# Last attention: V projected from gained x, with the norm's root applied to its rows when they are copied out

**Profile.** One profiled execution on the slowest core, in us unless ns is written; L12 is line 12 of the kernel. 1 busy time (PEld: TensorE's weight loads), 2 busy tenths in 40 slices (PEclk: granted clock), 3 DMA queues, 4 the chain that ended last, 5 costly groups with the idle time before them and its releaser, 6 DMA issues.

```text
span 2612.3 us, 32547 instructions
## 1 busy us (share of the span) xinstructions
PE 2511.1 (96%) x11718; PEld 2014.3 (77%) x11718; DVE 1112.6 (43%) x1475; ACT 617.7 (24%) x1164; POOL 1591.1 (61%) x1376
## 2 busy tenths in 40 slices
PE   7999788999999998999999999999998998999998
PEld 2777466888888886778888888888887787888886
DVE  4333765446333214586433323333213675533312
ACT  3221532111211102273211101111002564211100
POOL 1523135666666675555666676666776764666675
PEclk8999899999999999999999999999999998999999
DMA  6411442233332332201332333333333221333332
GB/s 232 139 35 57 173 155 75 96 96 97 97 96 96 97 104 81 68 9 49 107 96 96 97 105 104 97 96 96 98 105 100 83 67 41 97 96 96 96 105 80
DMA packets 68929, 249.07 MB, mean 95 GB/s; under 512 B 7536, under 2 KB 10096, under 8 KB 68208
## 3 DMA queue, kind: packets, MB, share of 16 engines
q1 hardware_dynamic: 63936, 232.81, 28.0%
q10 hardware_dynamic: 4912, 15.16, 1.6%
HBM read 245.85 MB, written 2.10 MB: 95 GB/s over the span
## 4 chain that ended last, share of the span: by engine, by line
PE 91%; DVE 5%; ACT 2%; issue 1%; POOL 1%; DMA 1%; SPq 0%; ACTq 0%; DVEq 0%; POOLq 0%
PE pb L445 71%; PE pb L951 3%; PE pb L894 2%; PE pb L679 1%; PE pb L832 1%; PE pb L619 1%; PE pb L937 1%; PE pb L486 1%; DVE tiny L1527 1%; PE pb L592 1%; PE pb L550 1%; PE pb L814 1%; DVE ar L1405 1%; PE pb L798 1%; PE pb L922 1%
## 5 line engine op out<-in xcount | busy, mean ns | idle before, releaser
L445 PE MATMUL pb<-ar,w_hi 128*128 128x512 f32 x5472 | 1699.0, 392 | 10.1 <-DVE ar L1402 5.0
L445 PEld LDWEIGHTS pb<-ar,w_hi 128*128 128x128 f32 x5472 | 1025.6, 188 | 240.2 <-issue 14.2
L445 PE MATMUL pb<-ar,w_lo 128*128 128x512 f32 x2736 | 1066.6, 390 | 0.0
L324 POOL TENSOR_TENSOR w_lo<-raw,w_hi 128x1024 fp32r<-128x1024 f32 x395 | 984.7, 2493 | 33.0
L445 PEld LDWEIGHTS pb<-ar,w_lo 128*128 128x128 f32 x2736 | 514.7, 188 | 108.1
L320 POOL TENSOR_TENSOR still<-still 128x1 f32<-128x1 f32 x395 | 79.7, 202 | 819.1 <-PE pb L445 596.5
L321 POOL TENSOR_SCALAR w_hi<-raw 128x1024 fp32r<-128x1024 f32 x395 | 422.0, 1068 | 0.0
L1664 DVE TENSOR_TENSOR tb<-pb,nb 128x512 f32<-128x512 f32 x88 | 60.9, 692 | 400.8 <-PE pb L445 400.8
L1585 DVE SCALAR_TENSOR_TENSOR x<-pb,x 128x512 f32<-128x512 f32 x48 | 36.5, 759 | 379.6 <-PE pb L445 377.4
L1670 DVE TENSOR_TENSOR ar<-tb,ar 128x512 f32 x88 | 154.8, 1759 | 92.4 <-ACT ar L1197 92.4
L1197 ACT ACTIVATE ar<-tb 128x512 f32 x88 | 55.7, 633 | 512.9 <-DVE tb L1667 512.9
(11 more groups left out here) (209 smaller groups left out, 2290.3 us busy)
## 6 DMA issues: line engine op xcount, KB each, us to landing
raw<-wstream SPq DMA_DIRECT2D x444, 512.0 KB, 3.5
x<-xt ACTq DMA_DIRECT2D x2, 2048.0 KB, 9.1
tb<-dft ACTq DMA_DIRECT2D x1, 2048.0 KB, 10.3
out<-x ACTq DMA_DIRECT2D x8, 256.0 KB, 2.2
rt<-nbias ACTq DMA_DIRECT2D x4, 384.0 KB, 3.2
nb<-nbias ACTq DMA_DIRECT2D x4, 384.0 KB, 3.3
tb<-ctxt ACTq DMA_DIRECT2D x1, 1024.0 KB, 13.4
rt<-rope ACTq DMA_DIRECT2D x1, 1024.0 KB, 5.0
```

What stands on the lines that cost most here:

```text
L324: pool.tensor_tensor(w_lo[:, n % SPLIT, :], raw[:, j, :], w_hi[:, n % SPLIT, :].bitcast(F32), ALU.subtract).then_inc(s_split, 1)
L445: mm = pe.matmul(pb[:, bank, :], W[a][:, n % SPLIT, k * P:(k + 1) * P], rhs(b, k0 + k), start=(first and k == 0 and i == 0), stop=(last an ...
```

**Old kernel.**

| what | value |
|---|---|
| time, median of 3 runs | 2612.46 us (2610.63 to 2613.07) |
| the profiled execution: its own time | 2614.07 us |
| the profiled execution: its span | 2612.3 us |
| TensorE (PE) busy | 2511.1 us, 96% of the span |
| GpSimd (POOL) busy | 1591.1 us, 61% |
| VectorE (DVE) busy | 1112.6 us, 43% |
| ScalarE (ACT) busy | 617.7 us, 24% |
| chain that ended last | PE 91%, DVE 5%, ACT 2%, issue, POOL and DMA 1% each |
| mean granted TensorE clock | 0.984 of full speed |

**Computes.**

```python
def rms_norm_2(x, g):
    xf = x.astype(jnp.float32)
    y = xf * lax.rsqrt(jnp.mean(xf * xf, axis=-1, keepdims=True) + EPS)
    return (y * g.astype(jnp.float32)).astype(x.dtype)
...
    # layer 1
    x = x + 0.5 * swiglu(h, ffn1_w_gate[layer], ffn1_w_up[layer], ffn1_w_down[layer])
    h = rms_norm_2(x, mix_norm[layer])
    x = x + odd_mixer(h, odd_w_qkv[i], c_rel_bias[i], odd_w_out[i], rows)
...
def odd_mixer(h, w_qkv, rel_bias, w_out, rows):
    q, k, v = jnp.split(h @ w_qkv, 3, axis=-1)
    ...
    return neighbourhood_attention(q, k, v, rel_bias, rows) @ w_out
```

**Patch.** Between ffn2 and V's projection a second form of the norm is written. Each x tile, once updated, is also split into H, times the norm's weights and in column order (norm "n6x"; one copy on ScalarE, one subtraction on VectorE). V's first half starts on H without a root. In its k-tile 3 TensorE makes the sum of squares, and four products with one column that give the same sums with the tokens on the partitions; ScalarE makes both roots. The complete normalized tiles now go to another area, O_H, which Q's and K's projections read. V's rows take the root as a scale for each partition when ScalarE and VectorE copy them out, the first half's ahead of tile 6 of the norm. GpSimd's wait for the norm moves behind the first three splits of the Q and K weights. Areas of the attention move to make room.

```diff
--- before.py
+++ after.py
@@ -156,10 +156,11 @@
         Y2 = [area(22528 + 4096 * s, KT, TOK) for s in range(2)]
 
         O_VY = [area(8192 + 4608 * s, 9, TOK) for s in range(2)]
-        O_QK = [[[area(17408 + 2048 * b + 1024 * w + 512 * s, 1, TOK)[:, 0, :] for s in range(2)]
+        O_QK = [[[area(2048 * b + 1024 * w + 512 * s, 1, TOK)[:, 0, :] for s in range(2)]
                  for w in range(2)] for b in range(2)]
 
-        O_PT = [[area(21504 + 4096 * side + 2048 * s, 4, TOK) for s in range(2)] for side in range(2)]
+        O_PT = [[area((4096, 25600)[side] + 2048 * s, 4, TOK) for s in range(2)] for side in range(2)]
+        O_H = [area(17408 + 4096 * s, KT, TOK) for s in range(2)]
         O_P = [tb[:, :, :].rearrange("p a b -> p (a b)")[:, 3 * P * i:3 * P * (i + 1)] for i in range(10)]
 
         def bias_buffer(hp):
@@ -225,13 +226,14 @@
         s_fold = sem("fold_matrix_written")
         s_zero = sem("band_corners_zeroed")
         s_lam = sem("lambda_exp")
+        s_accp, s_csum, s_rcol = sem("n6_sums_by_column"), sem("n6_column_sums"), sem("n6_column_roots")
         at = {n: sem("attn_" + n) for n in ("s", "mx", "e", "r", "p0", "p", "t", "hi", "lo", "o", "ob", "osq", "oss",
                                             "oln", "ors", "y", "yhi", "ylo")}
         bt = {n: sem("attn2_" + n) for n in ("s", "mx", "e", "sink", "r", "p", "t", "hi", "lo", "o", "yhi", "ylo")}
         ct = {n: sem("attn3_" + n) for n in ("s", "mx", "e", "p", "t", "hi", "lo", "o", "yhi", "ylo", "qk_hi", "bm", "r")}
         ht = {n: sem("conv_" + n) for n in ("s", "yhi", "ylo")}
         ft = {n: sem("ffn_" + n) for n in ("s", "a", "ahi", "alo")}
-        NORMS = ["n0", "n0c", "n1", "n2", "n3", "n4", "n5", "n6", "n7", "n8"]
+        NORMS = ["n0", "n0c", "n1", "n2", "n3", "n4", "n5", "n6x", "n6", "n7", "n8"]
         ns = {n: sem(f"norm_{n}") for n in ("sq", "acc", "ss", "ln", "rs", "t", "hi", "lo")}
         s_out = sem("stored")
 
@@ -247,15 +249,19 @@
         FFN_NEXT = {"ffn0": "n3", "ffn1": "n5", "ffn2": "n6", "ffn3": "n8"}
         FFN_NUM = {"ffn0": 0, "ffn1": 1, "ffn2": 2, "ffn3": 3}
 
-        LATER = {"n2": ("ffn1_g", 0), "n4": ("ffn2_g", 0), "n5": ("ffn1_g", 8), "n7": ("ffn2_g", 8)}
+        LATER = {"n2": ("ffn1_g", 0), "n4": ("ffn2_g", 0), "n5": ("ffn1_g", 8), "n6x": ("mix_g", 8), "n7": ("ffn2_g", 8)}
 
         def norm0(norm, what):
 
             def of(k):
+                if k == "n6x":
+                    return KT if what in ("hi", "lo") else 0
                 if what in ("ss", "ln", "rs"):
                     return 1
                 return 0 if (what == "t" and k in LATER) else KT
             return sum(of(k) for k in NORMS[:NORMS.index(norm)])
+
+        accp, rcol = nb[:, 0, :], tiny[:, 52:56]
 
         block = ctx.enter_context(nc.Block())
 
@@ -407,9 +413,9 @@
                     continue
                 if seg == "odd2_qk":
                     pool.wait_ge(s_ld["nmask"], 16)
-                    pool.wait_ge(ns["lo"], norm0("n6", "lo") + KT)
                     for i in range(3):
                         split(g0 + i, n0 + i)
+                    pool.wait_ge(ns["lo"], norm0("n6", "lo") + KT)
                     for w in range(32):
                         bias_mask(w)
                         i = 3 if w == 0 else (w + 7) // 2
@@ -758,7 +764,7 @@
                             pe.wait_ge(ft["alo"], JT * i + min(8 * c + 8, JT))
                             group(m, n0 + 44 + 3 * m + c, lambda b, k: A_FFN[b][:, k, :], None, t * 12,
                                   kn=min(8, JT - 8 * c), k0=8 * c, first=(c == 0), last=(c == 2))
-                if FFN_NEXT[name] not in LATER:
+                if FFN_NEXT[name] in ("n3", "n8"):
                     sum_squares(FFN_NEXT[name])
 
             ffn("ffn0")
@@ -882,13 +888,23 @@
 
             for half in range(2):
                 pe.wait_ge(s_ev, TILE0["odd2_v"])
+                if half == 1:
+                    pe.wait_ge(ns["rs"], norm0("n6", "rs") + 1)
+                    pe.wait_ge(s_rcol, 2)
                 for i in range(4):
                     n = SPL0["odd2_v"] + 4 * half + i
                     arrived(n)
                     for kk in range(2):
                         k = 2 * i + kk
                         if half == 0:
-                            pe.wait_ge(ns["lo"], norm0("n6", "lo") + k + 1)
+                            pe.wait_ge(ns["lo"], norm0("n6x", "lo") + k + 1)
+                            if k == 3:
+                                sum_squares("n6")
+                                pe.wait_ge(s_accp, 1)
+                                for t in range(4):
+                                    mm = pe.matmul(pb[:, 6, t:t + 1], accp[:, t * P:(t + 1) * P], ones[:, 0:1],
+                                                   start=True, stop=True)
+                                mm.then_inc(s_csum, 1)
                         for t in range(4):
                             for q, (a, b) in enumerate(PASSES):
                                 mm = pe.matmul(pb[:, 4 * half + t, :], H[a][:, k, t * P:(t + 1) * P],
@@ -946,9 +962,11 @@
 
                     pe.wait_ge(s_ev, TILE0["odd2_qk"] + (m - 1 if m > 1 else -4))
                     arrived(SPL0["odd2_qk"] + m)
+                    if m == 0:
+                        pe.wait_ge(ns["lo"], norm0("n6", "lo") + KT)
                 for k in (2 * piece, 2 * piece + 1):
                     for i, (a, b) in enumerate(PASSES):
-                        mm = pe.matmul(pb[:, m % 2, :], W[a][:, m % SPLIT, k * P:(k + 1) * P], H[b][:, k, :],
+                        mm = pe.matmul(pb[:, m % 2, :], W[a][:, m % SPLIT, k * P:(k + 1) * P], O_H[b][:, k, :],
                                        start=(k == 0 and i == 0), stop=(k == KT - 1 and i == 2))
                 if piece == 3:
                     mm.then_inc(s_group, 1)
@@ -1151,6 +1169,9 @@
             def next_norm(norm, m, evacuated):
 
                 act.wait_ge(s_ev, evacuated)
+                if norm == "n6":
+                    act.activation(col_order(H[0][:, m, :]), by_column(x[:, m, :]), ACT.Copy,
+                                   scale=vcol("mix_g", 8 + m)).then_inc(ns["hi"], 1)
                 if norm in LATER:
                     gain, i = LATER[norm]
                     scale = vec[:, VEC[gain] + i + m:VEC[gain] + i + m + 1] if isinstance(m, int) else \
@@ -1168,7 +1189,9 @@
                     act.wait_ge(ns["t"], norm0(norm, "t") + k + 1)
                     dst, src = H[0][:, k, :], tb[:, k % 2, :]
                     if permute:
-                        dst, src = col_order(dst), by_column(src)
+                        dst, src = col_order(O_H[0][:, k, :]), by_column(src)
+                    if permute and k == 6:
+                        v_rows_hi(0)
                     if shift is None:
                         act.activation(dst, src, ACT.Copy).then_inc(ns["hi"], 1)
                     else:
@@ -1267,15 +1290,23 @@
                 .then_inc(s_ld["nmask"], 16)
             ffn("ffn1")
             ffn("ffn2")
+            def v_rows_hi(half):
+
+                act.wait_ge(s_group, SPL0["odd2_v"] + 4 * half + 4)
+                for t in range(4):
+                    act.activation(O_VY[0][:, 4 * half + 1:4 * half + 5, t * P:(t + 1) * P],
+                                   pb[:, 4 * half + t, :].rearrange("p (a b) -> p a b", a=4), ACT.Copy,
+                                   scale=rcol[:, t:t + 1]).then_inc(s_vhi, 1)
+
+            act.wait_ge(s_csum, 1)
+            act.activation(tiny[:, 48:52], pb[:, 6, 0:4], ACT.Ln, scale=1.0 / D, bias=eps_col).then_inc(s_rcol, 1)
+            act.wait_ge(s_rcol, 1)
+            act.activation(rcol, tiny[:, 48:52], ACT.Exp, scale=-0.5).then_inc(s_rcol, 1)
+            act.wait_ge(s_rcol, 2)
             hi_tiles("n6", permute=True)
 
 
-            for half in range(2):
-                for t in range(4):
-                    act.wait_ge(s_group, SPL0["odd2_v"] + 4 * half + 4)
-                    act.activation(O_VY[0][:, 4 * half + 1:4 * half + 5, t * P:(t + 1) * P],
-                                   pb[:, 4 * half + t, :].rearrange("p (a b) -> p a b", a=4), ACT.Copy)\
-                        .then_inc(s_vhi, 1)
+            v_rows_hi(1)
 
             def load_bias(hp):
                 act.dma_start(bias_buffer(hp).rearrange("p (h c) -> p h c", h=2),
@@ -1590,6 +1621,12 @@
                     if m == 0 and seg == "even_out":
                         dve.wait_ge(s_ld["x2"], 16)
                     update(norm, m, bank0 + m % 4, scale(m), permute)
+                    if norm == "n6":
+                        dve.wait_ge(ns["hi"], norm0("n6x", "hi") + m + 1)
+                        dve.wait_ge(s_ev, tile0 + m + 1)
+                        dve.scalar_tensor_tensor(col_order(H[1][:, m, :]), by_column(x[:, m, :]), vcol("mix_g", 8 + m),
+                                                 col_order(H[0][:, m, :].bitcast(F32)), ALU.mult, ALU.subtract)\
```

(23 more changed lines are left out.)

**Estimate beforehand.** The prediction took TensorE to bound the kernel, standing still only between stages. Its terms, 7.0 + 1.9 - 1.14 - 1.0, summed to 6.8 us less, for 2605.7 us with a range of 2603.0 to 2609.5.

**Outcome.** About level: a run takes 0.27% less time than it did.

The changed kernel took 2608.05 us (median of 10 runs, 2603.17 to 2609.93), the kernel before 2614.43 us beside it (2610.63 to 2618.41): a ratio of 0.9973, with a 95% interval of 0.9965 to 0.9982, or 4.7 to 9.2 us of gain. The two medians alone differ by 6.38 us. The profiled execution has a span of 2605.9 us against 2612.3, at the same mean clock of 0.984.

The account below looks back on a forecast made before the run.

Parts of the forecast that it names:

- The time: Whole kernel: 6.8 us less, giving 2605.7 us; faster by over 0.2% was given 0.72.
- TensorE's gap: Between the SwiGLU's last update of x and V's projection: TensorE's wait shrinks from 7.8 to about 0.8 us, 7.0 gained.
- The clock: At V's start: with so short a gap the granted clock stays up instead of 0.54, 1.9 us gained.
- The work moved into V's stage: Inside V's projection: the sum of squares costs 1.14 us and the four new small products an estimated 1.0 us.
- The complete norm off the path: On VectorE during V: about 17 us, ending near 1998, ahead of Q's and K's start near 2010, so costing nothing.
- The way to the other side: SwiGLU's eight last tiles: strided subtractions of 1.34 us slow GpSimd's splits, costing 10.7 us, about 2616.4; no separate chance given.

**Why the prediction was right, and where a term of it was off.**

**The cause of the gain.** V's projection used to wait for the squares of the last x tile, the root and the first normalized tile; now it starts right after the last update, on tiles that were split long before, and the sum of squares is made in the middle of its work. From that update to the projection of Q and K the kernel takes 46.39 us instead of 53.22, 6.83 us less; the forecast was 6.8. With the sum of squares moved back ahead of V's first tile, and all else as changed, the kernel took 2613.79 us, 0.9997 of the kernel before: the whole gain hangs on that order.

**The time (forecast 2605.7 us, measured 2608.05).** The forecast took its 6.8 us from 2612.46 us, the median of 3 runs; 10 runs of the kernel before gave 2614.43, and that is 1.97 of the 2.35 us by which the forecast was low. The medians differ by 6.38 us.

**TensorE's gap (forecast 7.0 us).** From the start of the last update to V's first product it was 7.76 us and is 0.74: 7.02 us. Right.

**The clock (forecast 1.9 us, measured 1.46).** In the old gap TensorE was idle for 2.2 us, made the sum of squares, and was idle for 4.5 us; the granted clock fell in the second idle time and rose again with V's first products. The rows of the kernel before (window, us, busy time of PE, PEld, DVE, ACT, POOL, granted PE clock, DMA share, GB/s):

```profile
1963.00:1966.00 3.00, 0.83 (x3) 0.30 (x2) 1.38 (x2) 0.63 (x1) 2.51 (x4) 1.00 0.54 167
1966.00:1969.00 3.00, 0.70 (x2) 0.00 (x0) 0.88 (x2) 1.40 (x3) 1.73 (x1) 0.80 0.07 20
1969.00:1971.00 2.00, 0.00 (x0) 0.00 (x0) 1.51 (x2) 1.96 (x2) 0.00 (x0) 0.50 0.72 248
...
1974.00:1975.00 1.00, 1.00 (x5) 0.81 (x4) 0.96 (x2) 0.76 (x1) 0.00 (x0) 0.68 0.00 0
1975.00:1976.00 1.00, 1.00 (x6) 0.82 (x5) 1.00 (x2) 0.58 (x1) 0.00 (x0) 1.00 0.00 0
```

The 0.80 and the 0.68 are means over a change: the clock was 1.2 GHz when V started at 1971.21, and 2.4 GHz by 1975 us. The Trainium skill's page "TensorE: Matmul & The Clock Gate", section "What's actually happening", names these two levels, the lower one after idle time; this trace agrees. Useless products in the gap of the old kernel kept the clock at 1.00 and shortened V from 45.46 to 43.80 us with its start unchanged, so the clock alone was worth 1.66 us and tile waits nothing. The term was mis-sized because V was priced at the pace of Q's and K's products, 16.32 / 72 = 0.227 us each, or 43.5 us. At full clock V took 43.80 us in one piece, and 44.00 us in the changed kernel, where the small products cut it in two; that the cut is what costs the 0.20 us was not isolated, nor why even 43.80 is above 43.5.

**The work moved into V's stage (forecast 1.14 + 1.0 us, measured 0.86 + 0.79).** The first price was read where the sum of squares followed 2.2 us of idle time, and the second, for the four column products, rested on no row. Both were 0.2 to 0.3 us too high, 0.49 together, and the clock term was 0.44 too high on the other side. That the sum came out at 6.8 against 6.83 us is luck: these two errors cancelled. The price depends on where the products stand: between V's products at full clock 0.86 and 0.79 us, but 2.05 and 1.50 us when made after 5.3 us of waiting, at a clock of 0.50.

**The complete norm off the path (forecast: about 17 us, ending near 1998).** The conclusion held, the size didn't: its sixteen VectorE operations took 26.8 us, and it ended at 2005.4 us, 5.1 us ahead of Q's and K's first product. The price came from a stretch in which GpSimd mostly waited for a free weight buffer (until 1978.72 us, its row below). Now V's first half frees weight buffers at that time, so GpSimd splits weights during the norm. In the VectorE timeline of the kernel before (start, us, operation), two tiles while GpSimd waits:

```profile
1971.77 1.06 DVE L1402 TENSOR_TENSOR ar<-tb,ar 128x512 fp32r<-128x512 f32 x1
1972.86 0.75 DVE L1396 SCALAR_TENSOR_TENSOR tb<-x,vec,nb 128x512 f32<-128x512 f32 x1
1973.53 1.06 DVE L1402 TENSOR_TENSOR ar<-tb,ar 128x512 fp32r<-128x512 f32 x1
```

```profile
1978.72 0.30 POOL L320 TENSOR_TENSOR still<-still 128x1 f32<-128x1 f32 x1 [10.99 <-PE pb L894]
```

and in the changed kernel, VectorE's rows and then GpSimd's:

```profile
1980.25 3.20 DVE L1433 TENSOR_TENSOR ar<-tb,ar 128x512 fp32r<-128x512 f32 x1
...
1986.04 2.72 DVE L1427 SCALAR_TENSOR_TENSOR tb<-x,vec,nb 128x512 f32<-128x512 f32 x1
...
2002.58 2.85 DVE L1433 TENSOR_TENSOR ar<-tb,ar 128x512 fp32r<-128x512 f32 x2
```

```profile
1979.87 2.71 POOL L330 TENSOR_TENSOR w_lo<-raw,w_hi 128x1024 fp32r<-128x1024 f32 x1
...
1985.23 2.98 POOL L330 TENSOR_TENSOR w_lo<-raw,w_hi 128x1024 fp32r<-128x1024 f32 x1
```

An operation of 1.06 us that begins inside a split lasts 3.20 us and ends 0.9 us after the split does. That it is the split, and not the new area that the norm is written to, shows in the kernel with the sum of squares moved back ahead of V. Its norm is that of the changed kernel, but GpSimd waits for a free weight buffer through the first half of it. VectorE's rows, then GpSimd's:

```profile
1983.09 1.09 DVE L1433 TENSOR_TENSOR ar<-tb,ar 128x512 fp32r<-128x512 f32 x1
...
1987.30 3.21 DVE L1433 TENSOR_TENSOR ar<-tb,ar 128x512 fp32r<-128x512 f32 x1
```

```profile
1984.68 0.34 POOL L326 TENSOR_TENSOR still<-still 128x1 f32<-128x1 f32 x1 [12.17 <-PE pb L910]
...
1986.92 2.72 POOL L330 TENSOR_TENSOR w_lo<-raw,w_hi 128x1024 fp32r<-128x1024 f32 x1
```

The same operation takes 1.07 to 1.09 us in the first four tiles and 3.21 us inside the split, and the sixteen together 12.9 + 7.3 = 20.2 us. The Trainium skill's page "SBUF — State Buffer", section "SBUF: two separate sides", says that VectorE and GpSimd share a pair of ports as an exclusive lock, which a VectorE operation with two inputs in SBUF wants too when GpSimd reads SBUF, and that the later one is held up for the whole instruction. These rows agree; they show the hold-up, and not the port itself.

**The way to the other side (10.7 us if the new subtractions held up the weight splits).** It didn't happen. With the added copies and subtractions alone in the old kernel the SwiGLU's last tiles came every 15.07 us, against 15.04 without them. In the changed kernel the split, which comes first, keeps its time, as GpSimd's row and then VectorE's of one such tile show:

```profile
1950.56 2.40 POOL L330 TENSOR_TENSOR w_lo<-raw,w_hi 128x1024 fp32r<-128x1024 f32 x1
```

```profile
1951.16 2.67 DVE L1627 SCALAR_TENSOR_TENSOR ar<-x,vec,ar 128x512 fp32r<-128x512 f32 x1 [1.31 <-ACT ar L1173]
```

The split takes its usual 2.40 us, the subtraction 2.67 us, and VectorE has some 10 us to spare in every tile. All eight subtractions begin inside a split and take 2.59 to 2.69 us, so no run shows how long one takes alone; that it is they that are held up is an inference from the norm's rows above.

**What is left over.** The stretch gained 6.83 us and the span 6.4. The difference is 0.70 us by which the changed kernel reaches the last update later, less 0.27 us afterwards. It is there before the first new operation, and executions of the same code differ by more: six traces reach the first of the SwiGLU's last eight updates between 1857.52 and 1863.30 us. So it isn't the change's.

GpSimd's moved wait, a part of the change that the forecast gave no value, has none in the one run made of it: with it put back the stretch took 46.39 us again.

**What to carry to other kernels.**

Where a norm's root is a factor per row of a product's result, the product can start on the raw tiles, and the sum of squares can be made some k-tiles into it; check that the squares are ready by then (here they were ready 5.3 us after the update, and the sum began 9.2 us after it). A gap on TensorE costs its length and then the slow clock on whatever comes first after it, here 1.7 us more. Work moved under another stage should be priced by rows in which the engines of that stage are busy, GpSimd's beside VectorE's above all: here the norm took 26.8 us instead of 17.1, and 5.1 us of slack was left where the forecast saw 12.

**What the runs showed of the hardware that was not expected.**

Short full-precision products are dear at the low clock. The sum of squares took 0.86 us between V's products and 1.14 after 2.2 us of idle time in the old kernel, both at a clock of 1.00 (it was 1.00 up to 1967 us there), and 2.05 to 2.09 us after more than 5 us of idle time, at 0.50. The four column products took 0.79 us at 1.00 and 1.50 at 0.50. With the early splits alone added to the old kernel the sum of squares began 3.1 us later (5.20 us after the last update's start instead of 2.13), but V ended 5.2 us later: 1.0 us more went into the sum of squares and 1.2 us into V's products, at a clock that stayed at 0.50 until about 1980 us.
